# Choosing two of sixteen experts by comparisons within a group, in fewer steps, on one Trainium2 core

### What does this kernel compute?

```python
def grouped_moe(h, w_router, router_bias, w_gate, w_up, w_down):
    B, T, D = h.shape                       # T = 128 context or 512 latent tokens, D = 1024
    x = h.reshape(B * T, D)
    s = jax.nn.sigmoid((x @ w_router).astype(F32))            # 16 experts
    sb = s + router_bias.astype(F32)
    sbg = sb.reshape(-1, N_GROUPS, EXPERTS_PER_GROUP)         # 4 groups of 4
    gscore = jnp.sum(lax.top_k(sbg, GROUP_SCORE_K)[0], axis=-1)   # best two of each group
    g = jnp.argmax(gscore, axis=-1)
    gmask = jnp.arange(N_GROUPS)[None, :] == g[:, None]
    masked = jnp.where(gmask[:, :, None], sbg, -jnp.inf).reshape(-1, N_EXPERTS)
    _, eid = lax.top_k(masked, TOP_K)                         # two experts of the best group
    w = jnp.take_along_axis(s, eid, axis=1)
    w = w / jnp.sum(w, axis=-1, keepdims=True)
    gate = jnp.sum(jax.nn.one_hot(eid, N_EXPERTS, dtype=F32) * w[..., None], axis=1)
    a = jnp.einsum('nd,edf->nef', x, w_gate)                  # each expert 1024 x 256
    u = jnp.einsum('nd,edf->nef', x, w_up)
    act = jax.nn.silu(a) * u * gate[..., None].astype(x.dtype)
    return jnp.einsum('nef,efd->nd', act, w_down).reshape(B, T, D)

def reference(...):
    for i in range(DEPTH):                                    # DEPTH = 2
        hp = rmsnorm(xp, norm1[i]) * (1.0 + sc1p) + sh1p
        hs = rmsnorm(xs, norm1[i]) * (1.0 + sc1s) + sh1s
        # i = 0: retention mixer, 4 heads; i = 1: latent attention, 8 heads
        xp = xp + g1p * op
        xs = xs + g1s * os_
        xp = xp + g2p * grouped_moe(rmsnorm(xp, norm2[i]) * (1.0 + sc2p) + sh2p, ...)
        xs = xs + g2s * grouped_moe(rmsnorm(xs, norm2[i]) * (1.0 + sc2s) + sh2s, ...)
    y_prompt = rmsnorm(xp, norm_final)
    y_sample = rmsnorm(xs, norm_final)
```

### What does the change do?

The choice of experts: before, six sums of pairs give a group's score, and two rounds of maximum, equality, lowest index and one-hot give the two experts. After, `beats` holds for each expert of a group which of the three others beat it, a sum over those (`place`) is its place in its group, and places 0 and 1 of the chosen group are the two experts. The steps for the two chosen experts are merged into operations over both. `rank_done` is signalled after the ranks and again after the totals, which go to another bank. `pick_first` is one operation, with ranks that count from 1 (0 is a token that isn't chosen), `onehot` is made in two halves. The two stretches of idle products go from 6 and 8 to 2 and 3. TensorE makes the token lists after two of the eight column blocks of `first_rows`, and their final product after three. The last tile's router products have a bank of their own, and `router` makes them ahead of the sum of the tile before. Constants that follow from counting at 1 are left out below.

```diff
 R_BANK = (2, 6)
 ST_BANK = (3, 7)
+LAST_ST_BANK = (6, 4)
 V_BANK = (6, 7, 0, 1)
...
-        pairs = M["rt"][:, 640:760].rearrange("p (q e) -> p q e", e=6)
+        beats = M["rt"][:, 640:880].rearrange("p (q e j) -> p q e j", e=4, j=3)
+        both = lambda i: M["rt"][:, 80 * i:80 * i + 160].rearrange("p (o t e) -> p o t e", o=2, t=NT)
...
             return slice(t * P, (t + 1) * P)
+
+        def st_bank(l, t):
+
+            return LAST_ST_BANK[l] if t == PT else ST_BANK[l]
...
                 pe.wait_ge(S("hTd"), n * NT + t + 1)
-                if t:
-                    router_sum(l, t - 1)
-                else:
+                if 0 < t < PT:
+                    pe.wait_ge(S("rt_copied"), l * (NT + 1) + t)
+                if t == 0:
                     if l == 0:
                         pe.wait_ge(S("ada_act"), 10)
                     pe.wait_ge(S("rt_w"), l + 1)
@@ -1026,9 +1032,11 @@
                 for i in range(2):
                     for g in range(4):
                         k = 2 * g + i
-                        mm = mmul(bank[ST_BANK[l]][32 * g:32 * g + 32, 0:P], w_mod[:, at + NE * k:at + NE * k + 32], h2T[:, t % 2, k, :],
+                        mm = mmul(bank[st_bank(l, t)][32 * g:32 * g + 32, 0:P], w_mod[:, at + NE * k:at + NE * k + 32], h2T[:, t % 2, k, :],
                                   start=(i == 0), stop=(i == 1), tile_position=(0, 32 * g))
                 mm.then_inc(S("router_mm"), 1)
+                if t:
+                    router_sum(l, t - 1)
 
...
                     mm = mmul(bank[hf], ident[:], rows[:, 1, 1, cols], start=False, stop=True)
                 mm.then_inc(S("h2_sum"), 1)
-                idle_products(IDLE_BANK[l], 6)
+                idle_products(IDLE_BANK[l], 2)
 
                 pe.wait_ge(S("sel"), 2 * l + 1)
                 msk = rt[3]
                 flat = msk.rearrange("p t e -> p (t e)")
                 mmul(bank[5][:, 0:NT * NE], before[:], flat, start=True, stop=False)
                 for j in range(NT - 1):
-                    mmul(bank[5][:, (j + 1) * NE:NT * NE], ones[:],
-                         msk[:, j:j + 1, :].to_broadcast([P, NT - 1 - j, NE]), start=False, stop=(j == NT - 2))
-                mmul(bank[5][:, NT * NE:2 * NT * NE], ones[:], flat, start=True, stop=True).then_inc(S("rank_done"), 1)
+                    mm = mmul(bank[5][:, (j + 1) * NE:NT * NE], ones[:],
+                              msk[:, j:j + 1, :].to_broadcast([P, NT - 1 - j, NE]), start=False, stop=(j == NT - 2))
+                mm.then_inc(S("rank_done"), 1)
+                mmul(bank[ST_BANK[l]][:, 2 * P:2 * P + NT * NE], ones[:], flat, start=True, stop=True).then_inc(S("rank_done"), 1)
 
                 def first_rows(k):
                     for t in range(NT):
                         mm = mmul(banks(0, 2)[:, tile_cols(k)], h2_tile[t][:, tile_cols(k)], pick_first[:, t, :],
                                   start=(t == 0), stop=(t == NT - 1))
                     return mm
-                idle_products(IDLE_BANK[l], 8)
+                idle_products(IDLE_BANK[l], 3)
                 pe.wait_ge(S("sel"), 2 * l + 2)
                 pe.wait_ge(S("h2_ready"), (l + 1) * NT)
-                for k in range(4):
-                    mm = first_rows(k)
-                mm.then_inc(S("sel_mm"), 1)
-
-                pe.wait_ge(S("onehot"), l + 1)
+                first_rows(0)
+                first_rows(1)
+
                 for q in range(2 * NT):
+                    if q % NT == 0:
+                        pe.wait_ge(S("onehot"), 2 * l + q // NT + 1)
                     g = q % 4
                     mm = mmul(bank[6][32 * g:32 * g + 32, P:2 * P], sent[:, q].rearrange("p o e -> p (o e)"), onehot[:, q, :],
                               start=(q < 4), stop=(q + 4 >= 2 * NT), tile_position=(0, 32 * g))
                 mm.then_inc(S("rt_sum"), 1)
+                first_rows(2)
+                pe.wait_ge(S("rt_copied"), (l + 1) * (NT + 1))
+                mmul(bank[6][:, 0:32], sums_T, pick32[:], start=True, stop=True).then_inc(S("sel_mm"), 1)
+                first_rows(3).then_inc(S("sel_mm"), 1)
                 first_rows(4)
                 first_rows(5)
-                pe.wait_ge(S("rt_copied"), (l + 1) * (NT + 1))
-                mmul(bank[6][:, 0:32], sums_T, pick32[:], start=True, stop=True).then_inc(S("sel_mm"), 1)
 
                 def gathered_T(e):
                     pe.wait_ge(S(f"gath{e.par}"), l * (128 if e.par else 112) + e.half * 16 + (16 if e.par else 0))
@@ -1724,7 +1735,7 @@
             def router_copy(l, t):
 
...
                 act.wait_ge(S(f"x_back{t}"), 16)
@@ -1846,7 +1857,7 @@
 
                 def x_evac(e):
                     if isinstance(e.n, int) and e.n == 0:
-                        act.wait_ge(S("sel_mm"), 2 * l + 1)
+                        act.wait_ge(S("sel_mm"), 2 * l + 2)
                     else:
...
                 dve.wait_ge(S("sig_s"), l + 1)
-                s, sbias, msk, chosen, oh1, oh2, tmp, tmp2 = rt[:8]
+                s, sbias, order, chosen, oh1, oh2, tmp, tmp2 = rt[:8]
                 grp = lambda ap: ap.rearrange("p t (g e) -> p (t g) e", g=NG)
                 bc5 = lambda ap: ap.unsqueeze(1).to_broadcast([P, NT, NE])
-                bce = lambda ap: ap.unsqueeze(2).to_broadcast([P, NT, NE])
                 L = ch.link
                 L(v.tensor_tensor(sbias, s, bc5(bias_row[:]), ALU.add))
-                sgp = grp(sbias)
-                L(v.tensor_tensor(pairs[:, :, 0:3], sgp[:, :, 0:3], sgp[:, :, 1:4], ALU.add))
-                L(v.tensor_tensor(pairs[:, :, 3:5], sgp[:, :, 0:2], sgp[:, :, 2:4], ALU.add))
-                L(v.tensor_tensor(pairs[:, :, 5:6], sgp[:, :, 0:1], sgp[:, :, 3:4], ALU.add))
-                gsc, geq, gkey, gpen = rq[0], rq[1], rq[2], rq[3]
+                sgp, place = grp(sbias), grp(order)
+
+                for d in (1, 2, 3):
+                    v.tensor_tensor(beats[:, :, 0:4 - d, d - 1], sgp[:, :, d:4], sgp[:, :, 0:4 - d], ALU.is_gt)
+                    ins = v.tensor_tensor(beats[:, :, 4 - d:4, d - 1], sgp[:, :, 0:d], sgp[:, :, 4 - d:4], ALU.is_ge)
+                L(ins)
+                L(v.tensor_reduce(place, beats, AX.X, ALU.add))
+                L(v.scalar_tensor_tensor(out=grp(tmp), in0=place, scalar=2.0, in1=sgp, op0=ALU.is_lt, op1=ALU.mult))
+                gsc, geq, gkey = rq[0], rq[1], rq[2]
                 gmx, gidx = rq[4][:, 0:NT], rq[5][:, 0:NT]
                 t4 = lambda ap: ap.rearrange("p (t g) -> p t g", g=NG)
                 b4 = lambda ap: ap.unsqueeze(2).to_broadcast([P, NT, NG])
-                L(v.tensor_reduce(gsc, pairs, AX.X, ALU.max))
+                g5 = lambda ap: ap.unsqueeze(1).to_broadcast([P, NT, NG])
+                L(v.tensor_reduce(gsc, grp(tmp), AX.X, ALU.add))
                 L(v.tensor_reduce(gmx, t4(gsc), AX.X, ALU.max))
                 L(v.tensor_tensor(t4(geq), t4(gsc), b4(gmx), ALU.is_equal))
-                g5 = lambda ap: ap.unsqueeze(1).to_broadcast([P, NT, NG])
                 L(v.scalar_tensor_tensor(out=t4(gkey), in0=t4(geq), scalar=-100.0, in1=g5(idx16p[:, 0:NG]),
                                          op0=ALU.mult, op1=ALU.add))
                 L(v.tensor_reduce(gidx, t4(gkey), AX.X, ALU.min))
                 L(v.tensor_tensor(t4(geq), g5(idx16[:, 0:NG]), b4(gidx), ALU.is_equal))
-                L(v.tensor_scalar(gpen, geq, BIG, -BIG, ALU.mult, ALU.add))
-                L(v.tensor_tensor(grp(msk), sgp, gpen.unsqueeze(2).to_broadcast([P, NT * NG, 4]), ALU.add))
-
-                def top(src, oh):
-
-                    mx, ix = rq[6][:, 0:NT], rq[7][:, 0:NT]
-                    L(v.tensor_reduce(mx, src, AX.X, ALU.max))
-                    L(v.tensor_tensor(tmp, src, bce(mx), ALU.is_equal))
-                    L(v.scalar_tensor_tensor(out=tmp2, in0=tmp, scalar=-100.0, in1=bc5(idx16p[:]), op0=ALU.mult, op1=ALU.add))
-                    L(v.tensor_reduce(ix, tmp2, AX.X, ALU.min))
-                    L(v.tensor_tensor(oh, bc5(idx16[:]), bce(ix), ALU.is_equal))
-                top(msk, oh1)
-                L(v.scalar_tensor_tensor(out=msk, in0=oh1, scalar=-BIG, in1=msk, op0=ALU.mult, op1=ALU.add))
-                top(msk, oh2)
-                v.tensor_tensor(chosen, oh1, oh2, ALU.add).then_inc(S("sel"), 1)
-                for j, oh in enumerate((oh1, oh2)):
-                    L(v.tensor_tensor(tmp, s, oh, ALU.mult))
-                    L(v.tensor_reduce(wts[:, j, :], tmp, AX.X, ALU.add))
+                of_group = geq.unsqueeze(2).to_broadcast([P, NT * NG, 4])
+                v.scalar_tensor_tensor(out=grp(chosen), in0=place, scalar=2.0, in1=of_group, op0=ALU.is_lt, op1=ALU.mult)\
+                    .then_inc(S("sel"), 1)
+                v.scalar_tensor_tensor(out=grp(oh1), in0=place, scalar=0.0, in1=of_group, op0=ALU.is_equal, op1=ALU.mult)
+                L(v.scalar_tensor_tensor(out=grp(oh2), in0=place, scalar=1.0, in1=of_group, op0=ALU.is_equal, op1=ALU.mult))
```

(54 more changed lines are left out.)

### What did one profiled run look like?

The page is one execution under the profiler, slowest core; times in us unless marked ns, Lnnn a source line. Parts: engine busy times, 40 slices in busy tenths (PEclk is TensorE's granted clock), DMA queues, the critical chain, the costliest instruction groups (busy, mean ns, idle before and its releaser), DMA issues.

```text
span 1742.5 us, 17455 instructions
## 1 busy us (share of the span) xinstructions
PE 1672.8 (96%) x6368; PEld 944.3 (54%) x6368; DVE 721.4 (41%) x1214; ACT 261.9 (15%) x558; POOL 182.6 (10%) x280
## 2 busy tenths in 40 slices
PE   5999999999999999999899999899999999999996
PEld 3864474644756457654356444455566665654442
DVE  1425543356333553336564332322444434533224
ACT  5100000000000000000031110132233321111111
POOL 2000100011000110001101222110000000022222
PEclk9999999999999999999999999999999999999998
DMA  8532462014610164102576999760001023579994
GB/s 319 214 145 97 166 225 88 0 49 175 224 48 0 55 241 149 48 0 96 185 249 214 345 339 334 254 197 1 15 13 25 8 77 142 187 240 336 332 318 146
DMA packets 172546, 274.23 MB, mean 157 GB/s; under 512 B 26299, under 2 KB 121295, under 8 KB 167368
## 3 DMA queue, kind: packets, MB, share of 16 engines
q1 hardware_dynamic: 158088, 236.26, 39.1%
q0 software_dynamic: 8960, 26.71, 5.5%
q10 hardware_dynamic: 5440, 10.49, 1.7%
HBM read 245.91 MB, written 33.37 MB: 160 GB/s over the span
## 4 chain that ended last, share of the span: by engine, by line
PE 87%; DMA 4%; DVE 3%; SPq 2%; issue 1%; ACT 1%; POOL 0%; POOLq 0%; DVEq 0%; ACTq 0%
PE banks L1107 11%; PE banks L1183 11%; PE banks L1373 10%; PE banks L1082 8%; PE banks L1390 5%; PE banks L1505 4%; PE banks L1639 4%; PE banks L1179 3%; PE banks L1251 3%; DMA wr<-in_moe_w_down 3%; PE banks L1261 2%; PE banks L1239 2%; PE banks L1581 2%; PE banks L1459 2%; PE banks L967 2%; PE banks L1547 2%
## 5 line engine op out<-in xcount | busy, mean ns | idle before, releaser
L1373 PE MATMUL banks<-wr,arena 128*128 128x512 f32 x512 | 227.5, 597 | 4.8 <-DMA wr<-in_moe_w_down 4.0
L1183 PE MATMUL banks<-wr 128*128 128x512 f32 x432 | 191.4, 593 | 0.0
L1107 PE MATMUL banks<-wr 128*128 128x256 f32 x768 | 169.5, 379 | 0.0
L1107 PEld LDWEIGHTS banks<-wr 128*128 128x128 f32 x768 | 145.3, 190 | 22.7 <-issue 3.7
L1373 PEld LDWEIGHTS banks<-wr,arena 128*128 128x128 f32 x512 | 95.3, 191 | 114.8 <-issue 112.6
L1082 PE MATMUL banks<-wr,arena 128*128 128x512 f32 x320 | 143.4, 603 | 2.0 <-ACT arena L1746 2.0
L1183 PEld LDWEIGHTS banks<-wr 128*128 128x128 f32 x432 | 80.0, 190 | 91.2 <-issue 91.2
L1390 PE MATMUL banks<-wr,arena 128*128 128x512 f32 x256 | 115.4, 593 | 0.9 <-ACT arena L1862 0.9
L1082 PEld LDWEIGHTS banks<-wr,arena 128*128 128x128 f32 x320 | 60.5, 194 | 73.3 <-issue 72.3
L900 POOL DMA_INDIRECT acc_dram<-arena,put_ids x30 | 58.0, 1934 | 265.1 <-DVE arena L2424 256.5
L2409 DVE SCALAR_TENSOR_TENSOR arena<-banks,slot_w,arena 128x256 f32<-128x256 f32 x32 | 15.5, 484 | 167.6 <-ACT arena L1858 167.6
(11 more groups left out here) (329 smaller groups left out, 2173.8 us busy)
## 6 DMA issues: line engine op xcount, KB each, us to landing
wr<-in_w_ada SPq DMA_DIRECT2D x24, 2048.0 KB, 7.7
wr<-in_moe_w_gate SPq DMA_DIRECT2D x32, 1024.0 KB, 11.3
wr<-in_moe_w_up SPq DMA_DIRECT2D x32, 1024.0 KB, 14.0
wr<-in_moe_w_down SPq DMA_DIRECT2D x32, 1024.0 KB, 15.4
wr<-in_ret_w_in SPq DMA_DIRECT2D x12, 2048.0 KB, 13.9
wr<-in_ret_w_in SPq DMA_DIRECT2D x8, 1024.0 KB, 11.5
wr<-in_ret_w_out SPq DMA_DIRECT2D x4, 2048.0 KB, 7.8
arena<-mod_rows_dram SPq DMA_DIRECT2D x14, 512.0 KB, 7.1
```

The costliest lines, as they stand in the source:

```text
L1107: mm = mmul(dst[:, r * 256:r * 256 + 256], lhs, rhs, start=(start and r == 0 and k == 0), stop=(k == 3), skip_group_check=True)
L1183: mm = mmul(dst, X[X_OF[p]][:, k, cols], W[p][:, k, :], start=(k == 0 and p not in ("P2", "P7", "P3")), stop=(k == 3), skip_group_check=True)
L1373: mm = mmul(bank[2][:], xgT[:, e.par, k, :], expert_w(e.buf)[0][:, k].rearrange("p g f -> p (g f)"), start=(k == 0), stop=(k == KT - 1))
```

### How fast was the old version?

| | |
|---|---|
| three runs | median 1741.22 us (1737.92 to 1743.81) |
| the profiled execution's span | 1742.5 us |
| TensorE busy | 1672.8 us, 96% |
| VectorE busy | 721.4 us, 41% |
| ScalarE busy | 261.9 us, 15% |
| GpSimd busy | 182.6 us, 10% |
| share of TensorE in the chain that ended last | 87% |
| share of DMA in it | 4% |
| DMA queues' busy tenths, slices 21 to 26 of 40 | 6, 9, 9, 9, 7, 6 |

### What did the forecast say?

The dependent stretch from output projection to first expert product was taken to lie on the path in both layers; savings of 5.1 and 5.8 us sum to 10.9, 10.5 taken, giving 1730.7 us, range 1726 to 1738.

### Faster or slower?

New time over old: 0.992, so faster.

The changed kernel takes 1727.93 us (median of 4 runs, 1727.74 to 1729.84) against 1740.76 us (median of 4, 1737.92 to 1743.81) on the same chip: 12.8 us less, a ratio of 0.992 with a 95% interval of 0.9902 to 0.9939. In a second set of runs it took 1728.64 us against 1742.97, a ratio of 0.9926 (0.9903 to 0.9949). The profiled spans are 1742.5 before and 1727.8 after; 14.7 us lie between these two executions. The DMA queues' busy tenths in slices 21 to 26 are 7, 6, 9, 9, 9, 7 in the page of the kernel before (the six printed in the table ahead are those of slices 22 to 27) and 9, 6, 9, 9, 9, 7 after.

A forecast was written before the change was run, and what follows sets the result against it.

The forecast's parts named there:

- The chain of small VectorE steps: From the first biased score to TensorE's rank products, each layer: 6.2 us falls to about 3.4, saving 2.8 us.
- the work between the rank products and the row products: Idle products outlast VectorE; with fewer, VectorE limits at about 3.3 us: 1.6 us saved, about 2.4 in the second layer.
- the expert stage: Token lists end about 8 us earlier in all, so gathers and weight loads move forward and do not eat the gain.
- The router's last tile: The last tile's router products no longer wait for a copy: 0.6 to 0.7 us saved.
- The way to the other side: Fewer idle products halve TensorE's clock in row products and early experts, weights land no earlier: all given back, 1744 us.
- Ranks signalled ahead of totals: Between rank and row products: counted with fewer idle products and a single `pick_first`, together saving 1.6 and about 2.4 us.
- The row products and token lists: Ahead of the first expert product: the eighty row products are only reordered; waits for onehot may cost a few tenths.

### Why was the prediction right, and which terms were too small?

**What it said.** The chain of small VectorE steps that picks the experts is on the path in both layers and gets shorter; the work between the rank products and the row products stops outlasting VectorE; the expert stage, with its weights by DMA, shifts with it. Sum 10.9 us, 10.5 taken, 1730.7 us, with a range of 1726 to 1738. Measured: 1727.93 against 1740.76 us, 12.8 less, inside the range.

**The main cause** is the shorter dependent chain in front of TensorE, by its own length and by the wait that it takes from TensorE. With only the old choice put back into the changed kernel it took 1738.59 us, 9 to 11 us slower. The time from the chain's first step (the bias) to the rank products fell from 6.20 to 3.45 us in the first layer and from 6.20 to 3.44 in the second (1508.51 to 1514.71, then 1499.75 to 1503.19). With the old choice put back and TensorE kept busy during it by idle products (their result is not used), the kernel took 1733.21 us against 1728.64, 4.6 us slower, and the way from the first of the eight wide (128x512) products that run beside the choice to the first expert product was 2.5 us longer in each layer; the other part of the 9 to 11 us goes with TensorE's wait and the lower clock behind it. The predicted 2.8 us each was sized rightly: 3.4 us was forecast for the new chain, and it took 3.45. The old chain was taken as 23 steps of about 0.27 us; the timeline has 24, which start 0.21 to 0.28 apart, and their sum of 6.2 us is right.

**The router's last tile.** Its products no longer wait for a copy; predicted were 0.6 to 0.7 us in each layer. From the transposes before the last tile's to the bias step it was 6.94 us (903.87 to 910.81) and is 6.33 (904.19 to 910.52), 0.61 less. The second layer gives the same. It was not tried alone.

**From the rank products to the row products: the term that was too small.** Predicted was that the idle products in between no longer outlast VectorE, which would be the limit at about 3.3 us: 1.6 and 2.4 us saved. Measured were 2.15 (4.86 to 2.71) and 3.04 (5.74 to 2.70). VectorE is the limit, as forecast, but it was ready after 2.7 us.

Most of the saving is the clock and not the work: before the change TensorE stood idle for 1.96 and 2.01 us ahead of the rank products, and its clock then averaged 0.71 of full speed over 2 us in the first layer and 0.51 over 6 us in the second. After the change it waits 0.31 and 0.36 us and stays at 1.00. In the kernel before with more idle products ahead of the ranks and all eight behind them, this way took 3.20 and 3.29 us at a clock of 1.00. So 1.66 and 2.45 us of the saving are the clock, and 0.5 to 0.6 in each layer is left for fewer idle products and VectorE's shorter steps.

The prediction counted the low clock of the second layer among what would be saved, but gave the first layer's saving to the idle products, and it did not see that the ranks would come faster too. At 1.00 they did not hold VectorE up, which went from its own steps for the weights (end 915.56 us) straight on (915.60). With the old choice alone put back, VectorE waited 1.26 us for them in the second layer, at a clock of 0.50, and `pick_first` was ready 3.45 us behind the start of the rank products (1507.38 to 1510.83), near the predicted 3.3. That kernel took 1738.59 us, and 1733.21 with the wait filled by 15 idle products instead of 2; in the traces the filled one is 1.0 and 2.4 us shorter in the two layers.

The Trainium skill, "TensorE: Matmul & The Clock Gate", section "What's actually happening", says that the gate passes half the pulses when the engine has been idle and all of them when it has been busy. The trace agrees in the layers compared here, with 0.51 behind 2.01 us without work and 1.00 behind 0.36 us; in one stretch, the first layer's wide products of the kernel with more idle products, the clock was 0.67 and no run shows why.

**Fewer idle products are not a cause by themselves.** Cut alone in the kernel before, they gave a ratio of 1.0013 (0.9996 to 1.003): the row products started earlier, but forty instructions of them took 7.30 us at a clock of 0.62 instead of 4.63. Put back into the changed kernel, they cost 0.5 us in each layer by the trace (1731.16 us measured). The way to the other side that the prediction feared, a low clock in the row products, is thus real, but it belongs to the cut without the shorter chain. In the changed kernel the row products ran at 1.00.

**Ranks signalled ahead of totals.** The prediction counted this with the rest. At full clock the trace gives it next to nothing: the totals' product ends at 915.54 us, and VectorE's step before the one that needs the ranks ends at 915.56. It was not tried alone.

**The row products and token lists.** They were taken as only reordered, with a few tenths for waits. From their start to the first expert product it is 10.43 us instead of 10.13 in the first layer and 10.44 instead of 10.87 in the second, where before part of them ran at the low clock.

**Nothing is given back in the expert stage.** The indices for the gathers are made at 921.65 instead of 929.88 us, and TensorE's waits for weights in the first layer's experts add up to 2.4 us before and after. The prediction said that the stage would shift as a whole, and it did. What it did not have lies in single executions. In the profiled one before, sixteen instructions behind a wait of 1.97 us for weights took 8.72 us; in the traces of all seven other runs the longest such wait in the first layer was 0.84 to 1.54 us, and no such sixteen took over 7.2, also with the kernel before and only its idle products altered. The eight products behind the first mixture took 6.61 us before and 5.40 after, but 3.70 in another execution of the changed kernel, behind a wait of 3.0 to 3.2 us in all three. So these 2.8 us of the 14.7 between the two profiles are more likely chance than gain; the medians, 12.8 us apart, lie near the 12.05 of the two stretches. The single times go with the clock: in 26 runs of the kernel before, the fastest (1735.68 us) had a mean granted clock of 0.996 and the slowest (1749.73) 0.986; in 8 of the changed kernel the times are 1726.6 to 1732.9 and the clocks 0.991 to 0.993. Whether the change also makes such falls rarer is not shown.

### What carries over to other kernels?

Read an idle time of the busiest engine together with the clock behind it: here 2.01 us of waiting in the second layer cost another 3.1 us (the way to the first expert product with the wait filled, 20.6 us against 23.6), because the next products ran slower too. Shorten the chain of steps that it waits for first, and take filler work out only after that, in the measure in which the wait has gone; taken out alone it bought nothing here. Where several small VectorE operations do not need one another's results, put one wait behind the last of them.

### What did the runs show of the hardware?

- Comparisons of 20 to 60 elements per partition with no wait between them started 0.10 to 0.14 us apart; sums of 60 and 40 elements, where the second waited for the first, 0.26 us apart (911.09, 911.35). Of 80 elements it was 0.16 without a wait (913.67, 913.83) and 0.28 with one (912.06, 912.34). The Trainium skill, "VectorE: DVE Perf Modes", section "The DRAIN you can't avoid", says that eight copies with a semaphore after each take as long as with one after the last. For these small operations the trace differs, and the measurement decides: the waits are about half of the time from start to start.
- A wait of 2.86 us, ahead of which only four idle instructions stood, put forty row instructions at 7.30 us; a wait of 1.54 us for weights in the expert stage left sixteen instructions at 7.10, and one of 1.97 us in another execution put them at 8.72.
- A wait of 3.0 to 3.4 us behind the first mixture of experts was followed by the same eight products in 3.70 us in one execution and in 5.27 to 6.68 in the seven others.
- 13 more idle products in each layer (3.51 us for thirty instructions at full clock, in place of 0.61 for four) made a kernel about 5 us faster by the medians of two sets of runs on two chips (1738.59 and 1733.21 us; the kernel before had 1743.14 and 1742.97 there), as they stood in a wait.
